# Two hybrid layers with an expert step: layer 0's latent mLSTM and attention projections woven into the scans ahead of them, and the norm placed ahead of the expert steps

**Trace summary.** How to read it: one execution, slowest core, us unless ns; L and a number is a source line. 1 busy time by engine, 2 the same in 40 slices (tenths; PEclk the granted TensorE clock), 3 DMA queues, 4 the chain that set the end, 5 groups by cost and what they waited for, 6 DMA issues and landing times. The chain is left out here.

```text
span 5769.0 us, 61209 instructions
## 1 busy us (share of the span) xinstructions
PE 4026.0 (70%) x23448; PEld 2385.1 (41%) x23448; DVE 3192.2 (55%) x7506; ACT 872.9 (15%) x1615; POOL 2777.2 (48%) x2605
## 2 busy tenths in 40 slices
PE   7889787777999886555466558888898743344444
PEld 6677543445566744321244224556686400000000
DVE  5421676657844755575654444645375556566442
ACT  2311221224011112110010101233210100000000
POOL 0000044555552456677777771000025677777776
PEclk9999888889999987656588678999999855555555
DMA  7545477787998999999999994121469999999999
GB/s 283 198 172 168 143 252 265 260 307 268 334 365 279 347 356 382 381 373 393 393 407 406 402 392 154 39 57 50 136 241 372 356 409 405 389 405 396 407 404 369
DMA packets 628563, 1747.34 MB, mean 303 GB/s; under 512 B 84344, under 2 KB 182520, under 8 KB 626608
## 3 DMA queue, kind: packets, MB, share of 16 engines
q0 software_dynamic: 379904, 1384.47, 62.8%
q1 hardware_dynamic: 216880, 302.74, 15.8%
q10 hardware_dynamic: 31488, 56.23, 2.8%
HBM read 1711.16 MB, written 32.07 MB: 302 GB/s over the span
## 5 line engine op out<-in xcount | busy, mean ns | idle before, releaser
L2377 DVE CUSTOM_DVE_ANT_0 arena<-arena 128x1024 f32<-128x1024 f32 x1280 | 1547.8, 1223 | 1142.7 <-DMA arena<-in_peer_u,arena 1117.6
L1453 PE MATMUL bank<-arena 128*32 128x256 f32 x10240 | 1102.7, 523 | 1323.8 <-DMA arena<-in_peer_v,arena 1300.2
L3385 POOL DMA_INDIRECT arena<-in_peer_u,arena x1280 | 1389.9, 1086 | 1227.6 <-DVE arena L2377 515.6
L3385 POOL DMA_INDIRECT arena<-in_peer_v,arena x1280 | 1357.4, 1060 | 587.3 <-issue 317.2
L1453 PEld LDWEIGHTS bank<-arena 128*32 128x32 f32 x10240 | 245.2, 126 | 2108.6 <-DMA arena<-in_peer_v,arena 1859.4
L1329 PE MATMUL bank<-arena 128*128 128x256 f32 x2560 | 638.7, 410 | 6.2 <-issue 2.7
L875 PE MATMUL bank<-arena 128*128 128x512 f32 (+1 forms) x1600 | 626.5, 542 | 11.7 <-ACTq L2798 6.5
L1329 PEld LDWEIGHTS bank<-arena 128*128 128x128 f32 x2560 | 520.9, 207 | 129.7 <-issue 47.3
L875 PEld LDWEIGHTS bank<-arena 128*128 128x128 f32 x1600 | 310.4, 201 | 271.3 <-issue 255.0
L3393 POOL MEMSET arena<- 128x2048 f32 x3 | 5.4, 1805 | 776.3 <-DVE arena L2214 766.4
L1407 PE MATMUL bank<-arena 128*128 128x256 f32 x1280 | 300.6, 392 | 2.6 <-DVE arena L2228 1.7
(11 more groups left out here) (280 smaller groups left out, 3989.0 us busy)
## 6 DMA issues: line engine op xcount, KB each, us to landing
arena<-in_w_in SPq DMA_DIRECT2D x152, 1024.0 KB, 7.1
arena<-in_mod_w POOLq DMA_DIRECT2D x20, 2048.0 KB, 12.1
arena<-in_peer_wq SPq DMA_DIRECT2D x40, 1024.0 KB, 7.0
arena<-in_w_branch SPq DMA_DIRECT2D x30, 1024.0 KB, 6.6
arena<-in_w_out SPq DMA_DIRECT2D x20, 1024.0 KB, 8.0
arena<-in_peer_u,arena POOLq DMA_INDIRECT x1280
arena<-in_peer_v,arena POOLq DMA_INDIRECT x1280
arena<-in_w_branch SPq DMA_DIRECT2D x20, 512.0 KB
```

The costliest lines, as they stand in the source:

```text
L1453: i = mm(banks[6 + b // 2][32 * j:32 * j + 32, (b % 2) * W:(b % 2 + 1) * W], G["ws"][:, b % 2, SUB * m:SUB * (m + 1)], G["row"][ROW_BUFFER ...
L2377: v.tensor_tensor_reduce(u, u, G["beside"][n // SUB % 2], 1.0, 0.0, ALU.mult, ALU.add, G["dots"][n // SUB % 2][:, n % SUB:n % SUB + 1]).th ...
L3385: fl.done(eng.indirect_dma_start(G["row"][x], None, table, bass.IndirectOffsetOnAxis(ids[:, n:n + 1], 0)), f"row_landed{x}", (kind + "_lan ...
```

**Starting point.**

| | before |
|---|---|
| time, median of 3 | 5795.96 us (5770.27 to 5796.13) |
| profiled execution, its own time | 5770.82 us |
| its span in the profile | 5769.0 us |
| TensorE busy (matmul) | 4026.0 us, 70% |
| VectorE busy | 3192.2 us, 55% |
| GpSimd busy | 2777.2 us, 48% |
| ScalarE busy | 872.9 us, 15% |
| DMA moved | 1747.34 MB, mean 303 GB/s |
| mean granted TensorE clock | 0.787 |

**Reference program.**

```python
for l in range(DEPTH):                                   # 2 layers; D_MODEL 1024, 512 latent and 256 context tokens
    o_lat, o_ctx = token_mixer(
        modulate(x, norm1_g[l], sh1, sc1), modulate(ctx, norm1_g[l], csh1, csc1), ...)
    x = x + ga1 * o_lat
    x = x + ga2 * peer_ffn(modulate(x, norm2_g[l], sh2, sc2), ...)
    if not last:
        ctx = ctx + cga1 * o_ctx
        ctx = ctx + cga2 * peer_ffn(modulate(ctx, norm2_g[l], csh2, csc2), ...)
return rmsnorm(x, final_g)

def token_mixer(...):                                    # one input projection, four branches of width 512
    ...
    out_l = merge((conformer_conv(conv_l), ret_out(ret_y_l, ret_g_l), mlstm_out(mls_y_l, mls_o_l), att_y_l),
                  gate_l, w_branch, w_out)
    # retention and mLSTM: scans over chunks of 128 tokens, in both directions, 4 heads;
    # the latent scans start from the states that the context scans leave
    # attention: a window of 128 tokens each way, the context's keys, and a sink

def merge(ys, gates_pre, w_branch, w_out):
    acc = jax.nn.sigmoid(gates[0]) * (ys[0] @ w_branch[0])
    for i in range(1, N_BRANCH):
        acc = acc + jax.nn.sigmoid(gates[i]) * (ys[i] @ w_branch[i])
    return acc @ w_out

def peer_ffn(h, ...):                                    # 8 heads x 16 experts of 16384 for each token
    ...                                                  # scores, top_k of keys, top_k of candidates: expert, gate
    u_sel = jnp.take(u, expert, axis=0)
    v_sel = jnp.take(v, expert, axis=0)
    act = jax.nn.gelu(jnp.einsum('nd,nhkd->nhk', xb, u_sel), approximate=False)
    return jnp.einsum('nhk,nhkd->nd', gate * act, v_sel)
```

**Change tried.** In l0 the projections of mLSTM heads 2 and 3 go between the units of the scan of heads 0 and 1, and the attention projections between the units of the scan of heads 2 and 3. This needs buffers: the second half's keys, values and padded rows take the place where the convolution's and retention's results stand, so retention's result (1 MB) is stored to DRAM during the gate rows and read back when the attention begins, and its first reader in the merge waits for that. The attention's keys and values take the place that the routing's one-hot rows use, so they wait for the routing of PC0's second block. The first two latent row blocks of l0 are loaded during c0's query, and l0's norm comes before the first step of PC0's expert work and no longer between them. The core of the diff (TensorE's program, and what differs on the other engines):

```diff
@@ -251,7 +251,7 @@
     s = ["norm"]
     for h in range(2):
         s += [f"ret{h}"] * (h == 0 or not late(p)) + [f"rets{h}"]
-    s += ["rows", "mlss0", "mls1", "mlss1", "attn"] + ["conv"] * late(p)
+    s += ["rows", "mlss0"] + ["mls1"] * (not late(p)) + ["mlss1", "attn"] + ["conv"] * late(p)
     return s + ([f"{x}{f}" for f in range(len(halves_of(p))) for x in ("merge", "out", "query")] if p.out else [])
 
 
...
@@ -570,10 +570,12 @@
             x = base + 2 * p.n + nb * 2 * E1 + nb * 2 * P + p.n
             rows = lay(x, p.n, p.n, p.n, p.n)
             gw = lay(x + 8 * E1 + nb * W, KD * P)[0]
+            if late(p) and h:
+                k, v_, pad = lay(0, 2 * p.n, nb * 2 * E1, 2 * (p.n + 2))
             return dict(K=rows4(k, 2), Kf=k, V=v_.rearrange("p (t x e) -> p t x e", t=nb, x=2),
                         cols=cols.rearrange("p (t a r) -> p t a r", t=nb, a=2), m=m,
                         C=c_.rearrange("p (d s e) -> p d s e", d=2, s=2), y=rows4(y, nb), es=rows4(es, 2), kw=rows4(kw, 2),
-                        yc=rows4(yc, 2), pad=rows4(pad, 2), gw=rows4(gw, KD), a=rows[0], f=rows[1], b=rows[2], wp=rows[3], g=rows4(k, 2))
+                        yc=rows4(yc, 2), pad=rows4(pad, 2), padf=pad, gw=rows4(gw, KD), a=rows[0], f=rows[1], b=rows[2], wp=rows[3], g=rows4(k, 2))
 
         def attn_work(p):
             base = 4 * BB * LAT if p.out else 0
...
@@ -584,7 +586,10 @@
                 return dict(K=k, Kb=rows4(k, CB), V=rows4(v_, CB), S=s_.rearrange("p (s g n) -> p s g n", s=2, g=2),
                             PT=pt.rearrange("p (g j i) -> p g j i", g=2, j=2), diag=dg.rearrange("p (s g i) -> p s g i", s=2, g=2))
             k, v_, s_, pt, dg = lay_low(0, *sizes) if woven(p) else lay(base, *sizes)
-            return dict(K=k, Kb=rows4(k, NB), V=rows4(v_, NB), raw=rows4(s_[:, 0:2 * p.n], 2),
+            raw = s_[:, 0:2 * p.n]
+            if late(p):
+                k, v_, raw = SCO[:, 0:TOK], SCO[:, TOK:TOK + NB * P], mls_work(p, 0)["padf"][:, 0:2 * p.n]
+            return dict(K=k, Kb=rows4(k, NB), V=rows4(v_, NB), raw=rows4(raw, 2),
                         S=s_.rearrange("p (s g n) -> p s g n", s=2, g=2), PT=pt.rearrange("p (g j i) -> p g j i", g=2, j=5),
                         diag=dg.rearrange("p (s g i) -> p s g i", s=2, g=2))
 
...
@@ -648,6 +653,7 @@
         w_in = ins["w_in"]
         modr, xd, h2d, scd = ins["mod_rows"], ins["x_rows"], ins["h2_rows"], ins["score_rows"]
         retd, mlsd, attd, m0d = ins["ret_state"], ins["mls_state"], ins["attn_kv"], None
+        RET_Y, retyd = MA[:, BB * LAT:2 * BB * LAT], ins["ret_y"]
         gated = ins["gate_rows"]
 
         def w_view(a, k):
...
@@ -1346,6 +1352,8 @@
                     w = weight_wide(name)
                     for q in range(2):
                         b = bank(("branch", pn, f, j, i_, q), ring)
+                        if late(p) and i_ == 1:
+                            eng.wait_ge(*at("ret_y_back"))
                         for m in range(2):
                             for k in range(BB):
                                 i = mm(b[:, m * W:(m + 1) * W], w[:, k, (2 * q + m) * P:(2 * q + m + 1) * P], YS(p, i_)[:, k, half],
...
@@ -1490,13 +1498,18 @@
                     yield from ret(p, 1)
                 yield from ret_scan(p, 1)
                 yield from alternate(rows(p), mls(p, 0))
+                if late(p):
+                    u = units(p)
+                    yield from weave(mls_scan(p, 0), mls(p, 1), u["mls"] / u["scan"])
+                    yield from weave(mls_scan(p, 1), attn_in(p), u["attn_in"] / u["scan"])
+                    yield from attn_mix(p)
+                    yield from conv_late(p)
+                    yield from tail(p, 0)
+                    return
                 yield from mls_scan(p, 0)
                 yield from mls(p, 1)
                 yield from mls_scan(p, 1)
                 yield from attn(p)
-                if p.out:
-                    yield from conv_late(p)
-                    yield from tail(p, 0)
 
             def convolved(p):
                 u = units(p)
...
@@ -1523,8 +1536,10 @@
             fl.marks[("cost", "c0")] = costs
             pr.part("peer0")
             share_banks(BANKS)
+            for _ in norm(L0):
+                pass
             side, costs = peer(PC0), []
-            side_by_side("l0", mixer(L0), side, peer_steps(PC0), 1.0, costs)
+            side_by_side("l0", normed(L0), side, peer_steps(PC0), 1.0, costs)
             fl.marks[("cost", "l0")] = costs
             for _ in side:
                 pass
...
@@ -1983,11 +1998,13 @@
                 yield 0
 
             def mls(p, h):
-                if h and not woven(p):
+                if h and not (woven(p) or late(p)):
                     mn.stage((f"mls{h}", p.name))
                 M, pn = mls_work(p, h), p.name
                 cw, cb = par("mconv_w"), par("mconv_b")
-                if h == 0 or woven(p):
+                if late(p) and h:
+                    eng.wait_ge(*at("ret_y_kept"))
+                if h == 0 or woven(p) or late(p):
                     v.memset(M["pad"], 0.0).then_inc(*mn.step("mpad0", pn, h))
                     v.memset(M["V"][:, :, :, P:E1], 1.0).then_inc(*mn.step())
                     eng.wait_ge(*mn.latest())
...
@@ -2821,6 +2845,8 @@
             def rows(p):
                 if not woven(p):
                     mn.stage(("rows", p.name))
+                if late(p):
+                    dma(retyd, RET_Y, "ret_y_kept", ("ret_y_kept",))
                 M, pn, nb = mls_work(p), p.name, p.n // P
                 A_, F_, B, WP = (M[x] for x in ("a", "f", "b", "wp"))
                 eng.wait_ge(*at("mabs", pn))
...
@@ -2946,6 +2972,8 @@
 
             def attn_in(p):
                 A, pn, aq = attn_work(p), p.name, YS(p, 3)
+                if late(p):
+                    eng.wait_ge(*at("experts", PC0.first + 1))
                 if p.t0:
                     eng.wait_ge(*at("attn_kept", p.l))
                     dma(A["K"][:, 0:CTX], attd[p.l, :, 0:CTX], "attn_in")
...
@@ -2989,8 +3017,10 @@
                     fl.mark(("aq_ready", pn), mn.sem)
 
             def attn_mix(p):
-                if woven(p):
+                if woven(p) or late(p):
                     mn.stage(("attn", p.name))
+                if late(p):
+                    dma(RET_Y, retyd, "ret_y_back", ("ret_y_back",))
                 A, pn, aq = attn_work(p), p.name, YS(p, 3)
                 seq = [(t, f) for t in blocks_of(p) for f in range(AH // AKV)]
                 MX, NM, RC, SUM = AW
...
@@ -3459,7 +3496,7 @@
                 scores_left(before(p)[1], 1)
                 if p.t0 == 0:
                     layer_vectors(p.l)
-                x_rows_in(p, range(2 if gates_early(p, 0) else p.n // P))
+                x_rows_in(p, range(2 if late(p) else 0, 2 if gates_early(p, 0) else p.n // P))
 
             def x_rows_in(p, xs):
 
...
@@ -3508,6 +3545,10 @@
                 fl.mark(("loaded", name), f"weights_loaded{n % RING}")
                 if name in starts:
                     rows_in(starts[name])
+                if name == ("wq", "c0", 0, 1, 0):
+                    for e in ENG:
+                        eng.wait_ge(*at("end", e, ("out0", "c0")))
+                    x_rows_in(L0, (0, 1))
                 if name == ("conv_a", "l1", 1):
                     x_rows_in(L1, (2, 3))
                 if name[0] == "out" and name[3:] == ((1, 1) if name[2] == 0 else (0, 0)):
...
```

More of the change, by code:

```diff
@@ L1141, in mls_scan @@
                 ready = [("mk_ready", p.name, h), ("msilu", p.name, h)] + [("read", ("mv", p.name, h, t)) for t in range(p.n // P)]
-                mn.stage((f"mlss{h}", p.name), ready if woven(p) else None)
+                mn.stage((f"mlss{h}", p.name), ready if woven(p) or late(p) else None)
                 M, pn, nb = mls_work(p, h), p.name, p.n // P
@@ L2506, in _ @@
             pr.part("peer0")
+            for _ in norm(L0):
+                pass
             side = peer(PC0)
-            side_by_side("l0", mixer(L0), side, peer_steps(PC0), 1.0)
+            side_by_side("l0", normed(L0), side, peer_steps(PC0), 1.0)
             for _ in side:
@@ L3540, in program @@
                "mls_state": nc.dram_tensor("mls_state", (DEPTH, 2, 2, P, 2 * E1), F32).ap(),
+               "ret_y": nc.dram_tensor("ret_y", (P, BB * LAT), F32).ap(),
                "attn_kv": nc.dram_tensor("attn_kv", (DEPTH, P, 2 * CTX), F32).ap(),
```

**Predicted.** In-order TensorE was taken to set the pace, with DMA the tighter bound on the woven scans. 5796 - 18 (norm) - 40 (weave) = 5738, lowered to 5728 us for the high median of before; range 5685 to 5776.

**Effect.** Run time went down by 0.53%.

| | before | after |
|---|---|---|
| time, median of 13 | 5789.55 us (5770.27 to 5801.69) | 5758.37 us (5743.85 to 5778.98) |
| ratio, 95% interval | | 0.9947 [0.9935, 0.9959] |
| profiled execution, its own time | 5770.82 us | 5763.21 us |
| its span in the profile | 5769.0 us | 5761.4 us |
| DMA moved | 1747.34 MB | 1749.44 MB |

The change makes the kernel 0.53% faster, 31 us, under half of the 68 us between the start and the forecast of the prediction. The two profiled executions lie only 8 us apart, and the one of before is the fastest of its 13; the gain is therefore read from the medians, and the traces are used for stretches. In these traces the last weighted sum of PC0 still comes 30 us earlier after the change (1858.9 and 1828.6 us); most of the lead goes in PL0, whose weighted sums span 1513 us before and 1528 us after.

A forecast was written before the change was run, and what follows sets the result against it.

The forecast's parts named there:

- the norm's idle time would give 18 us: Norm, 637 to 682 us: row scaling waits of 35.8 us, shortened by earlier rows and no routing between, give about half.
- the weave would give 40 us: Two mLSTM scans and the projections behind them: woven, 296 us shrink by at most 51 us, taken as 40.
- 245 us of DMA bound the stretch from below: Two scans and their projections: DMA shares make 245 us of full transfer, tighter than 225 us of TensorE.
- the store and reload of retention's result hide: Retention result written and read back: about 2 MB, some 6 us of DMA, hidden behind the scans and the attention.
- what follows only starts earlier: Work behind the woven scans, at DMA shares 0.97 and 1.01: only starts earlier, so the gain is kept.
- The start of the sum: Whole kernel: the time before, 5796 us, from which the gains of 18 and 40 us were subtracted.
- the allowance of 10 us: Whole kernel: 5738 lowered to 5728 us, since the profiled execution took 5771 and the median of before stood high.
- The rival, that the woven stretch would grow to 330 us: Scans: woven vector and scalar work and the routing wait lengthen chains, 330 instead of 296 us; 5812 us, slower 0.06.

**Why the prediction was off by half.**

The main cause: more than half of TensorE's idle time in the scans was not the scans' chain but waiting for rows that the expert step gathers, and weaving projections into the scans leaves these waits where they are. From the first matmul of the first mLSTM scan to the first attention score, here called the stretch, they were 43.5 us before and 44.5 us after the change. The kernel with only the norm's part of the change (the norm ahead of the expert steps, the two row blocks loaded early, nothing woven) had 37.8 us of them, and against its stretch the weave gains 17.5 us (297.6 to 280.1 us). With no expert step placed in these 300 us the weave gains 40.0 us (210.5 to 170.5 us).

- **That the norm's idle time would give 18 us: right.** Retention begins 17 us earlier after the change, and 14.8 us of this are left where the first scan begins. With the norm's part alone the whole kernel was 0.23% faster, 13 us, with an interval of 0.08 to 0.38%.
- **That the weave would give 40 us: the term that was mis-sized; it gave 17.5 us.** It took the scans' idle TensorE time, 36 and 28 us, as holes of serial chains, all of which the projections could fill down to the bound of the DMA. The waits in the trace of before contradict that: 43.5 us of them in this stretch were for gathered v rows, all within the two scans, and only some 28 us for VectorE, in the scans' chains and for the keys at their start. The latter fell to 13 us, the others stayed. Part of the 40.0 us that the weave gains without expert steps is not filled idle time either: 14.1 us are matmuls that got shorter as the mean granted clock rose from 0.83 to 0.95; with expert steps it rose from 0.83 to 0.88, and this part is 3.1 us.
- **That 245 us of DMA bound the stretch from below: not contradicted, but not what bound it.** It takes 280.1 us at a DMA share of 0.85. With the rows of the gathers cut to half, the woven stretch still takes 258.5 us at 0.61 and keeps 32.8 us of the waits. With only the order of GpSimd's gathers shifted by two rows and all bytes kept, it takes 261.4 us at 0.93 and keeps 11.9 us of them. So both bytes and order hold the gathers back, and the runs do not rank them. The order can be followed in the trace: with four buffers for each kind of row, a gather waits for the dot that frees its buffer, that dot stands in VectorE's program behind whatever the mixer waits for, and the v gathers stand behind it on GpSimd. GpSimd waits 70.4 us for dots in the woven stretch and waited 86.2 us before. As for bytes, halving them raises the weave's gain from 17.5 to 26.9 us; the weave's own gain with the shifted order was not measured.
- **That the store and reload of retention's result hide: right.** They landed 7.0 and 9.5 us after their issue, and no engine waited for them.
- **That what follows only starts earlier: right by the medians.** The attention began 30.3 us earlier in the trace, the attention and the convolution took as long as before (121.0 and 314.1 us, against 121.9 and 314.5), and the medians differ by 31.2 us.
- **The start of the sum.** Before was 5789.55 us in 13 runs, 6 us under the first median; the allowance of 10 us for this was about right.
- **The rival, that the woven stretch would grow to 330 us: it did not happen.** The wait of the attention projections for the second block's routing cost nothing that shows, and the projections' activations put waits into VectorE's program (9.07 us in one place) but no growth.

The Trainium skill's page "Perfetto Trace Analysis", section "Optimization Strategy", says that regimes with different contended engines may gain by interleaving, and that one should find for each gap the semaphore that ends it. The traces agree with both halves: the interleaving gained 17.5 us, and the second half, done for each gap, would have shown the 43.5 us. The same section says that a gap that repeats can mean too few buffers. No run here added a buffer, so that is not tested. With the same four buffers, issuing the v gathers two rows earlier took away 32.6 us of the waits, and brought others in the stretch and in the attention.

What stays open: how much a fifth or sixth buffer of each kind would return was not tried; how the 22.5 us that the expert steps withhold divide between bytes, order and the dots and sums themselves is not shown; and the lengths of the stretch are read from one execution of each kernel, where the kernel before and the one with the norm's part alone, with the same order in the stretch, differ by 2 us.

**What to carry to other kernels.**

Before filling an engine's idle time with other work, split that idle time by what ended it: here only the part that belonged to the chain being overlapped was filled, and the waits for a third stream (gathers that run beside both) came along. Where several in-order engines share a side stream through a few buffers, as here, look at where each program stands when a buffer comes free; more work woven into them did not loosen that tie, and loosening it at one engine brought waits at another. Measure an overlap once with the side stream moved out of the way: the difference between the two gains, 22.5 us here, is what the side stream as a whole withholds, with what the granted clock adds to it.

**What the runs showed of the hardware that was not expected.**

Halving the gathered rows did not halve the time of their transfers. By the DMA view of the woven stretch, whole rows and then half rows (queue: packets, MB, share of 16 engines):

```profile
q0 software_dynamic: 20718, 75.45, 74.9%
```

```profile
q0 software_dynamic: 11500, 37.70, 48.9%
```

The number of packets fell as well, so the mean packet is hardly smaller, 3.6 and 3.3 KB. The time is 0.749 x 280.1 = 210 us for 75.45 MB, 2.8 us per MB, against 0.489 x 258.5 = 126 us for 37.70 MB, 3.4 us per MB. Beside this, the granted clock rose with the weave in both settings, from a mean of 0.83 to 0.88 with expert steps and to 0.95 without; TensorE's busy time for the same work fell by 3 us in the first case (226.0 to 222.8) and by 14 us in the second (168.0 to 153.9). The rest of the weave's gain is idle time that was filled: 14.3 us with expert steps (71.6 to 57.3) and 25.9 us without (42.5 to 16.6). With half rows the clock rose from 0.83 to 0.90, the busy time fell by 9.4 us (222.8 to 213.4) and the idle time by 17.5 us (62.6 to 45.1).
